# Three projection sections inside the attention heads, formed as seven quarter products

### Which function is being tuned?

```python
h = rms_norm(x, norm1_g) * (1.0 + scale1) + shift1
u = h @ w_in                                   # (1024, 1024) @ (1024, 5136)
(g_q, g_k, g_v, g_r, g_lr, d_q, d_k, d_v, gate_a, gate_b) = jnp.split(u, split_idx, axis=-1)
o_a = gla_branch(g_q, g_k, g_v, g_r, g_lr, ...)          # reads g_q|g_k, g_v, g_r: 512 columns each
o_b = diff_branch(d_q, d_k, d_v, cos, sin, ...)          # 4 heads, 2 softmaxes each, causal
merged = sigmoid(gate_a) * (o_a @ w_branch_a) + sigmoid(gate_b) * (o_b @ w_branch_b)
x = x + gate1 * (merged @ w_out)
x = x + gate2 * hier_moe(rms_norm(x, norm2_g) * (1.0 + scale2) + shift2, ...)
```

### Which lines change?

In heads 1 to 3 each section (1024 tokens by 1024 by 512 columns) is cut in two along tokens, along the inner dimension and along columns, which would be eight quarter products (512 by 512 by 256); it is formed from seven, m1 to m7, on sums of token quarters and of weight quarters. A quarter product is done in two halves, each two tiles of 128 tokens in one bank: eight products of 128x128 by 128x256. GpSimd forms the sums of tokens, VectorE those of the weights, in place; ScalarE evicts the first two products, VectorE adds the other five into the section in SBUF, and GpSimd adds one quarter at the end. The weights of the second and third of these sections are loaded by quarters of 512 KB as each quarter is released. Two gate rows are loaded later, and heads 1 to 3 are written out in place of a loop.

```diff
+        tok = [[hT[:, 4 * k:4 * k + 4, 512 * t:512 * t + 512] for t in range(2)] for k in range(2)]
+        by_pair = [[x.rearrange("p k (u t) -> p u k t", u=4) for x in row] for row in tok]
+        tok2, tok1s = (R3[:, 2048 * i:2048 * (i + 1)].rearrange("p (k t) -> p k t", k=4) for i in range(2))
+        tok2_pairs = tok2.rearrange("p k (u t) -> p u k t", u=4)
+        tok34 = gate[:, :, :].rearrange("p g n -> p (g n)").rearrange("p (u k t) -> p u k t", u=4, k=4)
+        quart = [wring[:, 1, 4 * (x % 2):4 * (x % 2) + 4, 256 * (x // 2):256 * (x // 2) + 256] for x in range(4)]
+        sect = [U[:, 1], U[:, 0], R2[:, 4096:8192].rearrange("p (t n) -> p t n", t=NT)]
...
-            load_section(4, O_GR)
-            load_section(5, O_GV)
+
+            def units_done(n, j):
+                e.wait_ge(s["proj_mm"], 3 * NT + 14 * n + j)
+
+            def load_quarter(x, off):
+                k, c = 4 * (x % 2), 256 * (x // 2)
+                e.dma_start(quart[x], w_in_v[:, k:k + 4, off + c:off + c + 256]).then_inc(ada_ld[x], 16)
+
+            for n, off in ((0, O_GR), (1, O_GV)):
+                units_done(n, 8)
+                e.wait_ge(s["w_sums"], 4 * n + 4)
+                load_quarter(0, off)
+                units_done(n, 10)
+                load_quarter(2, off)
+                units_done(n, 13)
+                load_quarter(3, off)
+                units_done(n, 14)
+                load_quarter(1, off)
...
+            e.tensor_sub(tok34, by_pair[0][1], by_pair[0][0]).then_inc(s["tok_sums"], 1)
+            e.wait_ge(s["tok_sums"], 1)
+            e.tensor_sub(tok34, by_pair[1][1], tok34).then_inc(s["tok_sums"], 1)
+            e.wait_ge(s["tok_sums"], 2)
+            e.tensor_sub(tok34, tok34, by_pair[1][0]).then_inc(s["tok_sums"], 1)
...
+            def next_sums(n, q):
+                c = slice(2 * q, 2 * q + 2)
+                e.tensor_sub(tok34[:, c], tok2_pairs[:, c], by_pair[1][0][:, c]).then_inc(s["tok_sums"], 1)
+
+            def low_right(n, q):
+                e.wait_ge(s["prod_added"], 12 * n + 5 + q)
+                c21 = sect[n][:, 2 * q:2 * q + 2, 256:512]
+                e.tensor_add(c21, sect[n][:, 4 + 2 * q:6 + 2 * q, 256:512], c21).then_inc(s["tok_sums"], 1)
...
+            stage_head(1)
+            e.wait_ge(s["proj_mm"], 3 * NT)
+            e.tensor_sub(tok1s, tok[0][1], tok[0][0]).then_inc(s["tok_sums"], 1)
+            e.wait_ge(s["tok_sums"], 4)
+            e.tensor_sub(tok2, tok[1][1], tok1s).then_inc(s["tok_sums"], 1)
+            e.wait_ge(s["tok_sums"], 5)
+            for n in range(3):
+                for q in range(2):
+                    product_done(n, q)
+                    c = slice(2 * q, 2 * q + 2)
+                    e.tensor_sub(tok34[:, c], by_pair[1][1][:, c], by_pair[0][1][:, c]).then_inc(s["tok_sums"], 1)
+                for q in range(2):
+                    product_done(n, 8 + q)
+                    if n < 2:
+                        next_sums(n, q)
+                    low_right(n, q)
+                if n < 2:
+                    stage_head(n + 2)
...
+            def product_of_pairs(b, x, q, rows):
+                for u in (2 * q, 2 * q + 1):
+                    for k in range(4):
+                        last = mm(bank(b)[:, 256 * (u % 2):256 * (u % 2) + 256], rows(u, k), quart[x][:, k, :],
+                                  k == 0, k == 3)
+                last.then_inc(s["proj_mm"], 1)
...
+            def m4(n, q):
+                if q == 0 and n == 0:
+                    e.wait_ge(s["in_ld8"], 64)
+                    e.wait_ge(s["tok_sums"], 3)
+                    read_by_scalar(0, 0)
+                elif q == 0:
+                    e.wait_ge(ada_ld[3], 96 + 16 * n)
+                    e.wait_ge(s["tok_sums"], 5 + 6 * (n - 1) + 3)
+                    added_by_vector(n, 0)
+                elif n > 0:
+                    e.wait_ge(s["tok_sums"], 5 + 6 * (n - 1) + 5)
+                product_of_pairs(7 - 2 * q, 3, q, lambda u, k: tok34[:, u, k, :])
...
+            def m5(n, q):
+                added_by_vector(n, 5 if q == 0 else 9)
+                product_of_pairs(7, 3, q, lambda u, k: tok1s[:, k, u * P:(u + 1) * P])
...
+            def attend(h):
+                n = h - 1
+                scores(h, 0)
+                m4(n, 0)
+                m4(n, 1)
+                scores(h, 1)
+                m1(n, 0)
+                turn(h, 0)
+                m1(n, 1)
+                scores(h, 2)
+                m2(n, 0)
+                m2(n, 1)
+                turn(h, 1)
+                weigh(h, 0)
+                scores(h, 3)
+                m6(n, 0)
+                m6(n, 1)
+                turn(h, 2)
+                weigh(h, 1)
+                scores(h, 4)
+                m7(n, 0)
+                m7(n, 1)
+                turn(h, 3)
+                weigh(h, 2)
+                scores(h, 5)
+                m5(n, 0)
+                turn(h, 4)
+                weigh(h, 3)
+                scores(h, 6)
+                m3(n, 0)
+                turn(h, 5)
+                weigh(h, 4)
+                scores(h, 7)
+                m5(n, 1)
+                turn(h, 6)
+                weigh(h, 5)
+                m3(n, 1)
+                turn(h, 7)
+                weigh(h, 6)
+                weigh(h, 7)
...
-            with e.Fori(1, NH) as h:
-                attend(h, h + 2)
+            attend_values()
+            for h in range(1, NH):
+                attend(h)
...
+            def product_read(n, j, b, dst, scale=1.0):
+                e.wait_ge(s["proj_mm"], 3 * NT + 14 * n + j + 1)
+                act(dst, bank(b).rearrange("p (x n) -> p x n", x=2), ACT.Copy, scale=scale).then_inc(s["proj_free"], 1)
...
+            def product_add(n, j, b, dst, other):
+                product_done(n, j)
+                tt(dst, other, bank(b).rearrange("p (x n) -> p x n", x=2), ALU.add).then_inc(s["prod_added"], 1)
+
+            def attend(h):
+                n = h - 1
+                w11, w12, w21, w22 = quart
+                up_right, low_left = ([sect[n][:, 4 + 2 * q:6 + 2 * q, c:c + 256] for q in range(2)] for c in (0, 256))
+                up_left = [sect[n][:, 2 * q:2 * q + 2, 0:256] for q in range(2)]
+                row_max(h, 0)
+                product_done(n, 1)
+                if n > 0:
+                    e.wait_ge(ada_ld[2], 96 + 16 * n)
+                    e.wait_ge(ada_ld[0], 96 + 16 * n)
+                tt(w22, w21, w22, ALU.add).then_inc(s["w_sums"], 1)
+                e.wait_ge(s["w_sums"], 4 * n + 1)
+                tt(w21, w11, w21, ALU.subtract).then_inc(s["w_sums"], 1)
+                row_max(h, 1)
+                combine(h, 0)
+                product_done(n, 3)
+                e.wait_ge(s["w_sums"], 4 * n + 2)
+                tt(w11, w22, w11, ALU.subtract).then_inc(s["w_sums"], 1)
+                row_max(h, 2)
+                combine(h, 1)
+                for q in range(2):
+                    product_add(n, 4 + q, 7 - 2 * q, up_left[q], up_right[q])
+                finish(h, 0)
+                product_done(n, 5)
+                e.wait_ge(s["w_sums"], 4 * n + 3)
+                tt(w12, w12, w11, ALU.subtract).then_inc(s["w_sums"], 1)
+                row_max(h, 3)
+                combine(h, 2)
+                for q in range(2):
+                    product_add(n, 6 + q, 7 - 2 * q, up_right[q], up_right[q])
+                finish(h, 1)
+                row_max(h, 4)
+                combine(h, 3)
+                for q in range(2):
+                    product_add(n, 8 + q, 7 - 2 * q, low_left[q], up_right[q])
+                finish(h, 2)
+                row_max(h, 5)
+                combine(h, 4)
+                e.wait_ge(s["tok_sums"], 5 + 6 * n + (4 if n < 2 else 3))
+                product_add(n, 10, 7, low_left[0], low_left[0])
+                product_add(n, 10, 7, up_right[0], up_right[0])
+                finish(h, 3)
+                row_max(h, 6)
+                combine(h, 5)
+                product_add(n, 11, 7, up_right[0], up_right[0])
+                finish(h, 4)
+                row_max(h, 7)
+                combine(h, 6)
+                e.wait_ge(s["tok_sums"], 5 + 6 * n + (6 if n < 2 else 4))
+                product_add(n, 12, 7, low_left[1], low_left[1])
+                product_add(n, 12, 7, up_right[1], up_right[1])
+                finish(h, 5)
+                combine(h, 7)
+                product_add(n, 13, 7, up_right[1], up_right[1])
+                finish(h, 6)
+                finish(h, 7)
...
```

More of the change, by code:

```diff
@@ L73 @@
 HI_NO = {x: sum(BUF[y] == BUF[x] and y in HALVED for y in list(BUF)[:i + 1]) for i, x in enumerate(BUF)}
-HI_BASE = [96, 96, 96, 96, 32, 16, 256, 256, 96, 48]
+HI_BASE = [128, 128, 128, 128, 32, 16, 256, 256, 64, 48]
 SEGS = []
@@ L98 @@
 in_ld8 proj_mm proj_free
-qk_sq qk_sum rope_done
+qk_sq qk_sum rope_done tok_sums w_sums prod_added
 mods_ps mods_row mods_col wr_read qk_tr qT_done kT_done
@@ L416, in _ @@
```

(220 more changed lines are left out.)

### What does the profiler show before the change?

How to read it: one execution, slowest core, us unless ns; L and a number is a source line. 1 busy time by engine, 2 the same in 40 slices (tenths; PEclk the granted TensorE clock), 3 DMA queues, 4 the chain that set the end, 5 groups by cost and what they waited for, 6 DMA issues and landing times.

```text
span 1535.9 us, 20475 instructions
## 1 busy us (share of the span) xinstructions
PE 1481.3 (96%) x8069; PEld 667.7 (43%) x8069; DVE 524.0 (34%) x1097; ACT 341.7 (22%) x668; POOL 104.6 (7%) x139
## 2 busy tenths in 40 slices
PE   4999999999999999999999999999998899999996
PEld 4545454555545555444444455533332233333332
DVE  6686433323233236522223354652111111111111
ACT  3513332323335414211111112211111111111110
POOL 1000000000000000000000001001011101111111
PEclk9999999999999999999999999999999999999999
DMA  9870201010101101011130742489999999999994
GB/s 377 292 274 0 91 0 55 0 55 0 41 0 41 28 1 28 28 41 41 41 123 0 319 188 109 171 311 340 410 407 414 409 394 396 402 411 406 405 413 150
DMA packets 74624, 292.36 MB, mean 190 GB/s; under 512 B 13136, under 2 KB 37934, under 8 KB 54577
## 3 DMA queue, kind: packets, MB, share of 16 engines
q1 hardware_dynamic: 67986, 274.51, 45.2%
q0 software_dynamic: 6560, 16.77, 4.4%
HBM read 277.47 MB, written 20.09 MB: 194 GB/s over the span
## 4 chain that ended last, share of the span: by engine, by line
PE 85%; DMA 8%; SPq 3%; DVE 2%; ACT 1%; issue 1%; POOL 0%; POOLq 0%; ACTq 0%; DVEq 0%
PE PS L717 80%; DMA R<-in_expert_w 5%; DMA HT<-in_expert_w 2%; DVE R L1640 1%; SPq L469 1%; PE PS L836 1%; SPq L474 1%; PE PS L1191 1%; ACT R L1312 1%; PE PS L1225 1%; PE PS L1094 0%; PE PS L781 0%; PE PS L728 0%; DMA R<-in_ada_w 0%; PE PS L952 0%
## 5 line engine op out<-in xcount | busy, mean ns | idle before, releaser
L717 PE MATMUL PS<-R 128*32 128x512 f32 (+5 forms) x3934 | 754.7, 573 | 11.5 <-DMA R<-in_expert_w 10.0
L717 PEld LDWEIGHTS PS<-R 128*32 128x32 f32 (+3 forms) x3934 | 260.5, 128 | 387.4 <-issue 375.7
L717 PE MATMUL PS<-R,HT 128*128 128x512 f32 (+1 forms) x768 | 341.4, 597 | 2.0 <-ACT R L1312 2.0
L717 PE MATMUL PS<-HT,R 128*32 128x512 f32 (+2 forms) x1200 | 296.4, 594 | 4.0 <-DMA WK<-in_expert_w 2.0
L1632 DVE TENSOR_TENSOR R<-R,PS 128x512 f32<-128x512 f32 (+1 forms) x95 | 71.5, 770 | 449.4 <-PE PS L717 449.3
L717 PEld LDWEIGHTS PS<-R,HT 128*128 128x128 f32 x768 | 142.5, 191 | 164.6 <-issue 161.2
L1312 ACT ACTIVATE R<-PS 128x512 f32<-128x512 f32 (+4 forms) x131 | 78.7, 609 | 437.3 <-PE PS L717 298.1
L717 PEld LDWEIGHTS PS<-HT,R 128*32 128x32 f32 (+1 forms) x1200 | 101.7, 131 | 135.3 <-issue 134.2
L717 PE MATMUL PS<-WK,R 128*32 128x512 f32 (+1 forms) x496 | 106.2, 593 | 1.4 <-DMA HT<-in_expert_w 1.2
L681 POOL DMA_INDIRECT out_rows<-R x36 | 52.3, 1453 | 298.6 <-DVE R L1640 154.0
L1640 DVE SCALAR_TENSOR_TENSOR R<-PS,R,gate 128x1024 f32<-128x1024 f32 (+1 forms) x23 | 28.5, 1238 | 128.7 <-PE PS L717 123.7
(11 more groups left out here) (247 smaller groups left out, 823.0 us busy)
## 6 DMA issues: line engine op xcount, KB each, us to landing
R<-in_expert_w SPq DMA_DIRECT2D x42, 2048.0 KB, 25.7
R<-in_expert_w SPq DMA_DIRECT2D x48, 1024.0 KB, 20.9
R<-in_ada_w SPq DMA_DIRECT2D x24, 1024.0 KB, 6.7
HT<-in_expert_w SPq DMA_DIRECT2D x11, 2048.0 KB, 23.8
HT<-in_expert_w SPq DMA_DIRECT2D x18, 1024.0 KB, 11.9
WK<-in_expert_w SPq DMA_DIRECT2D x7, 2048.0 KB, 25.3
R<-in_w_in SPq DMA_DIRECT2D x6, 2048.0 KB, 8.0
R<-in_w_in SPq DMA_DIRECT2D x16, 512.0 KB, 4.7
```

Of the source, the lines that this page charges most:

```text
L717: return nc.tensor.matmul(o, l, r, start=a, stop=z)
```

### How fast was the old version?

| | before |
|---|---|
| median of 3 runs | 1538.87 us |
| the profiled execution: time, span | 1537.67 us, 1535.9 us |
| TensorE busy | 1481.3 us (96%) |
| VectorE, ScalarE, GpSimd busy | 524.0, 341.7, 104.6 us |
| chain that ended last | PE 85%, DMA 8%, SPq 3%, DVE 2% |
| granted TensorE clock, mean | 0.993 |

### What was predicted before the run?

TensorE was taken to bound heads 1 to 3; seven products for eight remove 20.8 us, less 7 us of waits, so 14 us is kept: 1525 us, range 1518 to 1533 us, chance of faster 0.80.

### What happened to the run time?

About level: a run takes 0.47% more time than it did.

The changed kernel takes 1546.24 us (median of 5 runs, 1544.64 to 1548.94) against 1538.80 us before: a ratio of 1.0047, 95% interval 1.0031 to 1.0064, so it is slower by about 7 us. The profiled execution took 1547.81 us, span 1546.0 us.

A forecast was written before the change was run, and what follows sets the result against it.

The forecast's parts named there:

- the change acts on heads 1 to 3 alone: Heads 1 to 3: seven products for eight remove 6.9 us a head, 20.8 us in three; head 0 has no term.
- The way to the other side: GpSimd's sums slow VectorE or come late, 1.5 us at some seven joints a head: 1550 us; chance of slower 0.07.
- the smaller products run at full rate: Section products, heads 1 to 3: 256 columns take half the time of 512, about 0.22 us an instruction; weight load fits.
- The waits in heads 1 to 3: Waits given back in heads 1 to 3: 2.3 us a head, 7 us in all.
- the shorter fillers: Late in a head, work between scores and transposes falls from 7 us to half a product, 3.4 us.
- the transposes of tile 5: Late in a head: a wait at tile 5 of about 0.6 us.
- those of tile 6: Before tile 6's transposes VectorE has about 4.2 us of work against 3.4 us of filler: a stall near 1 us.
- all that follows moves along: After the heads: everything, expert loads included, is released by them and should move with them.

### Why was the prediction wrong?

The forecast was 1525 us, 1518 to 1533, faster; the kernel is slower, 1546.24 against 1538.80 us. The main cause is that the new sums of token quarters on GpSimd stop VectorE in attention head 0. Put alone into the kernel before, these five sums gave 1559.64 us, and stretched head 0 from 75.8 to 94.0 us; formed on VectorE instead, with all else of the change kept, they left head 0 at 75.2 us and the time at 1529.80 us, inside the forecast range.

**The step that failed: that the change acts on heads 1 to 3 alone.** The prediction summed an eighth of three sections, took off waits in three heads and called that the difference. The diff put three sums at the start of head 0 and two at its end, and these had no term. Their spans are 4.5 to 5 us each, and they run just where head 0 has nothing on TensorE to cover a VectorE delay: after the first scores, with half a section tile (3.6 us) as filler, and before the last transposes, with none. It cost 8.3 us of waiting, 5.8 us more at the other end, and about 4 us more (2.95 and 1.1) because TensorE, after standing idle, ran slower: the granted clock was 0.50, its lower level of 1.2 GHz, for about 6 us behind the first wait and about 3.4 us behind the second. These add up to the 18.2 us.

**How the engines exclude each other was not in the sum.** The trace shows a row of 0.17 us on VectorE lasting 4.00 us until GpSimd's sum ends, while reductions and instructions that read PSUM go on at their old durations beside it (0.66 and 0.35 us). With each sum cut into 16 pieces, GpSimd was busy for longer (7.61 for 4.95 us) and the kernel took 1528.02 us: VectorE waits for the one instruction that runs, so the length of a GpSimd instruction is the price, not its total work. The Trainium skill, in SBUF — State Buffer, section Who interferes with whom, states this as a rule: the two engines share a pair of SBUF ports that one instruction holds exclusively, against VectorE instructions with two SBUF inputs or in a two-port mode, and never against a reduction on this chip; the trace agrees, with 4.48 and 4.06 us for instructions with two SBUF inputs and 0.66 us for the reduction on SBUF between them. The instruction of 4.00 us has one SBUF input, and no row shows whether it ran in a two-port mode.

**The way to the other side was named with the right engine and the wrong place.** The prediction gave 1550 us if GpSimd's sums slowed VectorE by 1.5 us at each of some seven joints in a head, and gave a slower kernel a chance of 0.07. The time came out near that number by coincidence, through two waits of 8 us in head 0. In heads 1 to 3 only one joint a head met GpSimd, for 1.77 us.

**That the smaller products run at full rate was right.** 32 instructions of 256 columns take 6.96 us, 0.2175 us each, against 0.22 us forecast and 0.4325 us at 512 columns. Seven products then take 48.7 us a head instead of 55.4: 6.6 us saved, 6.9 forecast.

**The waits in heads 1 to 3 were near in size, not in kind.** Forecast were 2.3 us a head from the shorter fillers; measured are 1.77 us before a head's first transposes and later 0.20, 0.60 and 0.53 us, 3.1 in all. The first is again GpSimd beside VectorE, not a short filler: with GpSimd's two sums of the head started later, it vanished and the head took 73.88 us. The short fillers cost the other 1.3 us, less than forecast: 0.20 us before the transposes of tile 5 (forecast 0.6), 0.60 before those of tile 6 (near 1), and 0.53 before the last product with the values, where the kernel before had four section instructions and the changed one has none. 6.6 us saved less 3.1 us waited is 3.5 us a head, 10.6 in three; the heads gave back 9.4 us (the rest is not placed) where 14 was forecast; with the collision removed they gave 15.4 us (237.02 less 221.64). No run removed both collisions, the one in head 0 and the one in the later heads.

**That all that follows moves along was right.** From the end of the heads to the end of the kernel the two profiled executions differ by 0.15 us.

### What carries over to other kernels?

A sum handed to GpSimd is not off the path because GpSimd is idle: look what VectorE does in the same microseconds, and whether anything covers its delay; where nothing does, give VectorE the sum in its own idle time, cut it into short instructions, or start it in another stretch. And give every line of a diff a place in time before summing: here the stretch that lost was the one whose own work had not changed.

### What did the runs show of the hardware?

- While a GpSimd tensor_tensor on SBUF ran, VectorE's scalar_tensor_tensor, tensor_tensor and tensor_scalar with SBUF operands stood still until it ended (0.17 us became 4.48 and 4.00 us, 0.44 us became 4.06); tensor_reduce (0.66 us), a reciprocal (0.17 us) and instructions reading PSUM (0.35 us) did not. A VectorE instruction that waits gets in when the running GpSimd instruction ends, even when GpSimd has its next one ready: among 16 pieces that follow each other without a wait between them, instructions of 0.17 us took 0.22 to 0.53 us.
- GpSimd is held up too: its second sum of 128x1024 in a head took 3.40 us instead of 2.35 when VectorE's weight sum had begun 0.05 us earlier.
- A GpSimd sum of 128x2048 in float32 took 4.50 us, the same on VectorE 2.28 us. The Trainium skill, in GPSIMD Engine Reference, section 3.1, gives 4497 and 2293 ns for an addition of that size, and the trace agrees.
- A long wait can cost TensorE more than its length: the 8.29 us of idle time were followed by about 6 us at a granted clock of 0.50, in which instructions took up to 1.7 times as long (6.02 for 3.65 us, 1.22 for 0.70), 2.95 us in all by the starts of the rows (7.20 us from 188.23 to 195.43, against 4.25 us before). Of the shorter waits some were followed by such a spell and some not: none behind 2.40 us in the kernel before or 1.77 us in the changed one (granted clock 1.00), but one of about 3 us behind 2.46 us with the sums in pieces, and one behind 2.28 us in head 1 with the sums on VectorE (0.50).
